# Input projection of a hybrid decoder step: moving the split of the next weight block from a block's beginning to behind its second tile

## The chip, the core and the metric

The kernel runs on one core of a Trainium2 chip. The metric is the device time of one execution in microseconds (us); smaller is better. TensorE (PE) does the matrix products, VectorE (DVE) and ScalarE (ACT) the element-wise work and the emptying of PSUM banks, GpSimd (POOL) some small element-wise work, and SyncE (SP) issues most DMAs.

## The reference

One inference step of a decoder layer for 512 prompt tokens and 8 x 8 sampled tokens that share the weights. What matters here is the first stage, with the part of the mixing that is woven into it:

```
h = rmsnorm(x, g_mix)                       # 576 rows of 1024
z = h @ w_in                                # 1024 -> 7 x 512
q_r, k_r, v_r, g_r, q_a, k_a, v_a = split(z)
q_a, k_a = rmsnorm per head
retention(q_r, k_r, v_r): chunks of 128 tokens, scores * decay, running state
group norm per head, times silu(g_r)
```

Windowed attention, the output projection, cross attention and a mixture of 32 experts follow, stage after stage.

## The kernel before

**The program.** `trunk_step` calls seven stages one after the other: `project_in`, `mix`, `project_middle`, `cross_attend`, `project_back`, `route` and `experts`. Each is a block with one instruction stream for each engine, in program order, tied together by semaphores alone. A stage ends when the streams of all engines have ended.

**The projection.** `project_in` and `project_back` both call `dense`. In `project_in` the weights have nb = 7 blocks of 512 columns, in the order gate, retention q, k, v, attention q, k, v, and the rows have nt = 5 tiles: four of 128 prompt rows and one of 64 sampled rows. A step k = 5 b + n is the product of tile n with block b. For a prompt tile PE does 8 chunks of three matmuls (lines 364 to 366: high x high, high x low, low x high), for the sampled tile 8 chunks of two (lines 361, 362). After each step PE runs the hook `tensor(pe, k)`, which holds the retention's own transposes and matmuls for that step.

**The split of a weight block.** A block of 2 MB arrives by DMA in one of two buffers (line 152; SP issues block b when all steps of block b - 2 are done). Then it is split in four parts: `split_w` on ACT copies the rounded high part (line 235), `split_w` on DVE subtracts it from the weight (line 309). PE waits for both before a block's first step (lines 357, 358).

**The order on ACT and DVE.** ACT goes through the steps with `finish(k)`: it waits for PE's product, for the sampled tile copies the lower half out (line 247) and waits for DVE's sum (line 328), stores the result to `z` (line 433) and runs the hook `scalar(act, b, n, ...)`. DVE runs the hook `vector(dve, b, n, ...)` for each step. Before the change both engines split block b + 1 when they come to the first tile of block b, ahead of that tile's own work. ACT therefore sits at the DMA's semaphore, with the stores of finished products behind it, and DVE sits behind ACT.

**The work around it.** In block 1 (retention q) and block 2 (retention k), DVE's hook multiplies each stored tile by decay weights (line 500). PE's hook transposes it one step later: in steps 6 to 15 PE waits for `weighted` before the four transposes of line 600, and the matmuls of the next step stand behind these in PE's stream. ACT's hook stores the transposed tile (line 487). At steps 5, 7, 9, 11 and 13 DVE's hook also runs `gate` (lines 586 to 589, a reciprocal among them). From step 16 on come the retention's scores, decays (line 509), outputs and states, its group norm (`centre`, `gate_out`), and in blocks 4 and 5 the per-head norm of attention q and k: ACT squares (line 469), DVE sums (line 549), POOL takes the root (line 687), DVE multiplies twice (lines 575, 576). The last of these multiplications releases SP (`ka_done`, line 748), which then issues the stores of lines 748 to 758 before its part of the stage is over. In step 20 POOL also makes `spread_v` (line 716), which PE needs in step 23, and from step 12 on the products rotate through three PSUM banks.

Of the kernel before, what the change touches and what calls it, by code (L numbers as in the profile page):

```python
# [125 lines left out]
def over(ap, n):  # L126

    k = len(ap.shape)
    return ap.unsqueeze(k).to_broadcast([*ap.shape, n])
# [26 lines left out]
def dense(nc, m, name, src, weights, tiles, store, hooks={}, gain=None, widths=None, junk_at=None, arrived=None, first=None, later=None, few_from=None):  # L156
# [7 lines left out]
    nt, nb = len(tiles), len(weights.blocks)  # L164

    def bank_of(k):
        return m.bank[k % (4 if few_from is None or k < few_from else 3)]
# [24 lines left out]
    with nc.Block() as block:  # L192
        @block.sync
        def _(sp):
            if first is not None:
                first(sp)
            for b in range(weights.sent, nb):
                if b >= 2:
                    sp.wait_ge(mm_done, (b - 1) * nt)
                weights.load(sp)  # L200
            if later is not None:
                later(sp, mm_done)
# [17 lines left out]
        @block.scalar  # L220
        def _(act):
            def norm(n):
                r = widths[n]
                arrived(act, n)
                if n >= 2:
                    act.wait_ge(sq_done, n - 1)
                act.activation(junk[n % 2][:r, :], src[:r, n, :], ACT.Square,
                               accum_out=m.stat[:r, n:n + 1]).then_inc(sq_done, 1)

            def split_w(b):  # L230
                act.wait_ge(loaded[b % 2], 16 * (b // 2 + 1))
                if b >= 2:
                    act.wait_ge(mm_done, (b - 1) * nt)
                for i in range(PARTS):
                    act.activation(wh[b % 2][:, part(i)], w[b % 2][:, part(i)], ACT.Copy).then_inc(wh_done, 1)  # L235

            def split_rows(n):
                if normed:
                    act.wait_ge(ht_done, 2 * n + 2)
                c = slice(n * P, n * P + NS) if sampled(n) else full(n)  # L240
                act.activation(hth[:, :, c], m.ht[:, :, c], ACT.Copy).then_inc(hth_done, 1)  # L241

            def finish(k):
                b, n = divmod(k, nt)
                act.wait_ge(mm_done, k + 1)
                if sampled(n):
                    act.activation(low_rows, eighths(bank_of(k)[NS:]), ACT.Copy).then_inc(low_out, 1)
                    act.wait_ge(summed, b + 1)
                if normed and b == 0:
                    act.wait_ge(rstd_done, n + 1)  # L250
                store(act, bank_of(k), b, n).then_inc(stored, 1)
                if "scalar" in hooks:
                    hooks["scalar"](act, b, n, stored, k)


            if "scalar_start" in hooks:
                hooks["scalar_start"](act)
            if normed:
                norm(0)
            split_rows(0)  # L260
            split_w(0)
            if normed:
                norm(1)
            split_rows(1)
            if normed:
                for n in range(2, min(4, nt)):
                    norm(n)
            for n in range(2, nt):
                split_rows(n)
                if n == nt - 1:  # L270
                    split_w(1)
                finish(n - 2)
                if normed and n + 2 < nt:
                    norm(n + 2)
            if nt == 2:
                split_w(1)
            for k in range(nt - 2, nb * nt):
                if k % nt == 0 and nt <= k < (nb - 1) * nt:
                    split_w(k // nt + 1)
                finish(k)  # L280
            if "scalar_end" in hooks:
                hooks["scalar_end"](act)

        @block.vector
        def _(dve):
            if normed:
                arrived(dve, 0)

            def scale_rows(n):
                r = widths[n]  # L290
                for j in range(2):
                    dve.wait_ge(turned, 2 * n + j + 1)
                    dve.tensor_tensor(m.ht[:, 4 * j:4 * j + 4, n * P:n * P + r],
                                      m.bank[4 + j][:].rearrange("p (c n) -> p c n", c=4)[:, :, :r],
                                      over(gain[:, 4 * j:4 * j + 4], r), ALU.mult).then_inc(ht_done, 1)

            def split_rows(n):
                dve.wait_ge(hth_done, n + 1)
                if sampled(n):
                    c = slice(SEQ, T)  # L300
                    dve.tensor_tensor(hth[:, :, T:TP], m.ht[:, :, c], hth[:, :, c].bitcast(F32), ALU.subtract).then_inc(htl_done, 1)
                    return
                dve.tensor_tensor(htl[:, :, full(n)], m.ht[:, :, full(n)], hth[:, :, full(n)].bitcast(F32),
                                  ALU.subtract).then_inc(htl_done, 1)

            def split_w(b):
                for i in range(PARTS):
                    dve.wait_ge(wh_done, PARTS * b + i + 1)
                    dve.tensor_tensor(wl[b % 2][:, part(i)], w[b % 2][:, part(i)], wh[b % 2][:, part(i)].bitcast(F32),  # L309
                                      ALU.subtract).then_inc(wl_done, 1)  # L310

            if normed:
                scale_rows(0)
                scale_rows(1)
            split_rows(0)
            split_w(0)
            for n in range(1, nt):
                if normed and n >= 2:
                    scale_rows(n)
                split_rows(n)  # L320
            for b in range(nb):
                if b + 1 < nb:
                    split_w(b + 1)
                for n in range(nt):
                    if sampled(n):
                        dve.wait_ge(low_out, b + 1)
                        o = eighths(bank_of(b * nt + n)[:NS])
                        dve.tensor_tensor(o, o, low_rows, ALU.add).then_inc(summed, 1)
                    if "vector" in hooks:
                        hooks["vector"](dve, b, n, stored, b * nt + n)  # L330
            if "vector_end" in hooks:
                hooks["vector_end"](dve)
# [2483 lines left out]
```

## Time and profile before

| | |
|---|---|
| time, median of 3 runs | 1072.06 us (1071.05 to 1072.9) |
| time of the profiled execution | 1069.88 us |
| its span, first to last instruction | 1068.0 us |
| PE matmul busy | 880.4 us, 82% |
| PE weight load busy | 623.4 us, 58% |
| DVE busy | 523.4 us, 49% |
| ACT busy | 349.1 us, 33% |
| POOL busy | 133.3 us, 12% |
| mean granted TensorE clock | 0.929 of full speed |
| projection's first product matmul to its last | 16.8 to 241.9 us |
| first matmul of the next stage | 244.25 us |

Times in the trace are counted from the first instruction. A busy share is an average over seven stages with different limits, so what a change of the first stage is worth is read in the stretch from 17 to 244 us.

### The profile page before, as it was taken

The numbers are of one execution on the slowest core, as the hardware profiler recorded it, in microseconds if no ns is written. First come the engines' busy times: TensorE is split into PE (matmuls) and PEld (weight loads), VectorE is DVE, ScalarE is ACT, GpSimd is POOL, SyncE is SP. The second block draws the span as 40 slices with busy tenths as digits, with TensorE's granted clock in tenths as the row PEclk, the third lists the DMA queues.
The fourth block names the chain that finished last, engine by engine and source line by source line (L and its number), as shares of the span: only waits on it lengthen the run. The fifth ranks groups of instructions, "written<-read, shape, count | busy, mean of one in ns | idle before, by whom it ended". The sixth has DMA issues, their size and how long they took to land. (4 is left out here: it accounts for less than half of the span.)

```text
span 1068.0 us, 14301 instructions
## 1 busy us (share of the span) xinstructions
PE 880.4 (82%) x5695; PEld 623.4 (58%) x5695; DVE 523.4 (49%) x866; ACT 349.1 (33%) x636; POOL 133.3 (12%) x153
## 2 busy tenths in 40 slices
PE   5988999997888875999999588799529997878790
PEld 4867888886655554887788466578523442233230
DVE  4466446755565554456645465452463333132335
ACT  4523323424455455556643234343200111010010
POOL 2000005460000000004213000000001111110100
PEclk9999999999999998999999799889758999898895
DMA  8102221448786729405242345554566999999957
GB/s 275 53 27 80 79 80 41 177 165 272 278 310 236 260 105 385 155 1 167 70 158 79 118 185 209 200 187 198 200 247 257 420 420 421 421 420 422 420 215 273
DMA packets 73221, 231.85 MB, mean 217 GB/s; under 512 B 22336, under 2 KB 22976, under 8 KB 58688
## 3 DMA queue, kind: packets, MB, share of 16 engines
q1 hardware_dynamic: 64032, 220.33, 54.2%
q0 software_dynamic: 4608, 9.45, 2.4%
q10 hardware_dynamic: 4512, 1.12, 0.5%
q8 instruction: 47, 0.77, 0.3%
q14 instruction: 22, 0.18, 0.1%
HBM read 219.47 MB, written 18.74 MB: 223 GB/s over the span
## 5 line engine op out<-in xcount | busy, mean ns | idle before, releaser
L2397 PE MATMUL bank<-gate_up,slot_rows_t 128*64 128x512 f32 x512 | 128.9, 661 | 25.8 <-DMA gate_up<-w_exp_up 23.9
L2397 PEld LDWEIGHTS bank<-gate_up,slot_rows_t 128*64 128x64 f32 x512 | 42.5, 151 | 110.0 <-issue 78.2
L2602 DVE TENSOR_TENSOR slot_rows_t<-bank,g_moe 128x512 f32<-128x512 f32 x32 | 20.7, 687 | 150.7 <-PE bank L2391 150.7
L364 PE MATMUL bank<-in_wh,in_hth 128*128 128x512 f32 x224 | 90.7, 405 | 3.2 <-DVE in_wl L309 3.2
L365 PE MATMUL bank<-in_wl,in_hth 128*128 128x512 f32 x224 | 88.8, 396 | 0.0
L366 PE MATMUL bank<-in_wh,in_htl 128*128 128x512 f32 x224 | 88.7, 396 | 0.0
L1369 PE MATMUL bank<-mid_wh,mid_hth 128*128 128x512 f32 x160 | 64.2, 401 | 5.5 <-DVE mid_wl L1535 5.5
L2411 PE MATMUL bank<-down,hidden_t 128*64 128x512 f32 x256 | 58.5, 597 | 8.4 <-issue 7.3
L2555 ACT ACTIVATE swish<-bank 128x256 f32<-128x256 f32 x16 | 6.1, 384 | 176.7 <-PE bank L2397 176.7
L1370 PE MATMUL bank<-mid_wl,mid_hth 128*128 128x512 f32 x160 | 63.4, 396 | 0.0
L1372 PE MATMUL bank<-mid_wh,mid_htl 128*128 128x512 f32 x128 | 50.8, 397 | 0.0
L364 PEld LDWEIGHTS bank<-in_wh,in_hth 128*128 128x128 f32 x224 | 43.1, 192 | 12.8 <-ACT in_hth L241 3.5
L366 PEld LDWEIGHTS bank<-in_wh,in_htl 128*128 128x128 f32 x224 | 43.0, 192 | 9.4
L365 PEld LDWEIGHTS bank<-in_wl,in_hth 128*128 128x128 f32 x224 | 43.1, 192 | 8.6
L934 PE MATMUL bank<-ident,k_part 128*128 128x128 f32 x320 | 42.5, 285 | 3.6 <-DVE window_k_t L1157 3.1
L934 PEld LDWEIGHTS bank<-ident,k_part 128*128 128x128 f32 x320 | 36.1, 145 | 12.6 <-issue 5.8
L309 DVE TENSOR_TENSOR in_wl<-in_w,in_wh 128x1024 fp32r<-128x1024 f32 x28 | 32.4, 1220 | 21.1 <-ACT in_wh L235 21.1
L433 ACT ACTIVATE z<-bank,stat 128x512 f32<-128x512 f32 (+1 forms) x35 | 23.7, 679 | 56.7 <-PE bank L366 47.1
L2411 PEld LDWEIGHTS bank<-down,hidden_t 128*64 128x64 f32 x256 | 20.2, 136 | 35.6 <-issue 35.6
L1535 DVE TENSOR_TENSOR mid_wl<-mid_w,mid_wh 128x1024 fp32r<-128x1024 f32 x32 | 39.0, 1279 | 2.9 <-ACT mid_wh L1394 2.9
L1369 PEld LDWEIGHTS bank<-mid_wh,mid_hth 128*128 128x128 f32 x160 | 30.7, 192 | 11.9 <-issue 5.7
L2344 POOL DMA_INDIRECT slot_rows<-moe_rows_dram,slot_token x16 | 16.4, 1028 | 152.3 <-PE bank L2391 124.3
(362 smaller groups left out, 1836.5 us busy)
## 6 DMA issues: line engine op xcount, KB each, us to landing
gate_up<-w_exp_gate SPq DMA_DIRECT2D x32, 1024.0 KB, 22.7
gate_up<-w_exp_up SPq DMA_DIRECT2D x32, 1024.0 KB, 24.2
down<-w_exp_down SPq DMA_DIRECT2D x32, 1024.0 KB, 24.0
in_w<-w_in SPq DMA_DIRECT2D x7, 2048.0 KB, 8.2
k_part<-cache_win_k SPq DMA_DIRECT2D x24, 512.0 KB, 5.3
v_part<-cache_win_v SPq DMA_DIRECT2D x24, 512.0 KB, 5.7
k_part<-cache_win_k SPq DMA_DIRECT2D x8, 1024.0 KB, 9.3
v_part<-cache_win_v SPq DMA_DIRECT2D x8, 1024.0 KB, 8.5
```

What stands on the lines that cost most here:

```text
L309: dve.tensor_tensor(wl[b % 2][:, part(i)], w[b % 2][:, part(i)], wh[b % 2][:, part(i)].bitcast(F32), ALU.subtract).then_inc(wl_done, 1)
L364: pe.matmul(o, hi, wh[b % 2][:, c, :], start=(c == 0), stop=False)
L365: pe.matmul(o, hi, wl[b % 2][:, c, :], start=False, stop=False)
L366: last = pe.matmul(o, lo, wh[b % 2][:, c, :], start=False, stop=(c == C8 - 1))
L433: return act.activation(z[ZB[b]][:rows(t), t, :], bank[:rows(t), :], ACT.Copy, scale=m.stat[:rows(t), 16 + t:17 + t])
L934: last = pe.transpose(m.bank[KEY_BANK[c]][:, q * P:(q + 1) * P], win.k[part][:, c - FC * part, q * P:(q + 1) * P], m.ident[:, :])
L1369: pe.matmul(o, hi, wh[:, c, :], start=(c == 0), stop=False)
L1370: last = pe.matmul(o, hi, wl[:, c, :], start=False, stop=(sampled(k) and c == C8 - 1))
L1372: last = pe.matmul(o, lo, wh[:, c, :], start=False, stop=(c == C8 - 1))
L1535: dve.tensor_tensor(M.lo[b][:, part(i)], M.w[b][:, part(i)], M.hi[b][:, part(i)].bitcast(F32), ALU.subtract).then_inc(wl_done, 1)
L2397: last = pe.matmul(bank[64 * h:64 * h + 64, :], B.xt[k % 2][:, c, 64 * h:64 * h + 64], B.gu[k % 3][h][:, :, c, :], start=(c == 0), stop=(c ...
L2411: last = pe.matmul(m.bank[4 + j][64 * h:64 * h + 64, :], B.hidt[n % 2][:, k, 64 * h:64 * h + 64], B.dn[n % 3][h][:, k, 512 * j:512 * j + 5 ...
```

## The change

ACT splits block b + 1 when it comes to the third tile of block b (behind `finish` of the second), for b from 1 to 5. DVE does its part at the same place of its own stream, behind the hook of the second tile and ahead of the third's. The split of block 1 stands where it stood: on DVE ahead of the loop, on ACT during block 0. The weight DMAs and their waits, PE's stream and all hooks are as before. `project_back` has two blocks, so that its order does not change.

```diff
@@ ACT
             for k in range(nt - 2, nb * nt):
-                if k % nt == 0 and nt <= k < (nb - 1) * nt:
+                if k % nt == 2 and nt <= k < (nb - 1) * nt:
                     split_w(k // nt + 1)
                 finish(k)
@@ DVE
                 split_rows(n)
+            if nb > 1:
+                split_w(1)
             for b in range(nb):
-                if b + 1 < nb:
-                    split_w(b + 1)
                 for n in range(nt):
+                    if n == 2 and 1 <= b < nb - 1:
+                        split_w(b + 1)
                     if sampled(n):
```

## Rows read from the trace of the kernel before

**Rows 1.** Windows of 20 us: PE, PEld, DVE, ACT, POOL busy, clock, DMA, GB/s

```profile
60.00:80.00 20.00, 17.55 (x76) 14.45 (x77) 14.53 (x14) 4.06 (x7) 0.00 (x0) 0.91 0.00 1
...
200.00:220.00 20.00, 20.00 (x90) 16.57 (x89) 17.51 (x23) 8.43 (x13) 9.81 (x9) 1.00 0.37 135
...
260.00:280.00 20.00, 16.38 (x216) 12.56 (x207) 11.74 (x29) 8.80 (x26) 0.00 (x0) 0.91 0.70 256
```

**Rows 2.** Waits of PE from 40 to 290 us: total, times, longest

```profile
PE bank L600 <- DVE z L500: 6.5, 2, 3.7
...
PE bank L883 <- PEq L192: 2.4, 1, 2.4
```

**Rows 3.** Timeline of PE: start, duration, line, idle before

```profile
58.39 0.39 PE L366 MATMUL bank<-in_wh,in_htl 128*128 128x512 f32 x1
62.45 0.83 PE L600 MATMUL bank<-ident,z 128*128 128x128 f32 x4 [3.67 <-DVE z L500]
...
70.04 0.60 PE L600 MATMUL bank<-ident,z 128*128 128x128 f32 x4
...
75.97 0.60 PE L600 MATMUL bank<-ident,z 128*128 128x128 f32 x4
...
86.10 0.46 PE L600 MATMUL bank<-ident,z 64*128 64x64 f32 x4
...
95.06 0.66 PE L600 MATMUL bank<-ident,z 128*128 128x128 f32 x4 [2.83 <-DVE z L500]
...
101.03 0.60 PE L600 MATMUL bank<-ident,z 128*128 128x128 f32 x4
...
112.27 0.48 PE L364 MATMUL bank<-in_wh,in_hth 128*128 128x512 f32 x1
...
190.93 0.39 PE L364 MATMUL bank<-in_wh,in_hth 128*128 128x512 f32 x1
...
216.32 0.39 PE L364 MATMUL bank<-in_wh,in_hth 128*128 128x512 f32 x1
```

**Rows 4.** Windows of 2 us, PE alone: busy, granted clock, DMA share, GB/s

```profile
62.00:64.00 2.00, 1.55 (x7) 0.70 0.03 8
64.00:66.00 2.00, 2.00 (x6) 0.50 0.00 0
...
94.00:96.00 2.00, 0.94 (x6) 1.00 0.03 8
```

**Rows 5.** Timeline of ACT: the split of block 2

```profile
56.06 3.90 ACT L235 ACTIVATE in_wh<-in_w 128x1024 fp32r<-128x1024 f32 x4 [5.36 <-DMA in_w<-w_in]
```

**Rows 6.** Timeline of DVE in blocks 1, 4, 5 and 6

```profile
57.16 4.63 DVE L309 TENSOR_TENSOR in_wl<-in_w,in_wh 128x1024 fp32r<-128x1024 f32 x4 [7.83 <-ACT in_wh L235]
61.71 0.68 DVE L500 TENSOR_TENSOR z<-z,ret_wq 128x512 f32<-128x512 f32 x1
...
67.48 0.69 DVE L500 TENSOR_TENSOR z<-z,ret_wq 128x512 f32<-128x512 f32 x1
70.96 0.69 DVE L500 TENSOR_TENSOR z<-z,ret_wq 128x512 f32<-128x512 f32 x1 [2.79 <-ACT z L433]
...
173.67 1.41 DVE L576 TENSOR_TENSOR z<-z,g_q 128x512 f32<-128x512 f32 x1
...
179.07 0.69 DVE L549 TENSOR_REDUCE head_sums<-scr 128x8 f32<-128x512 f32 x1 [3.27 <-ACT scr L469]
...
200.37 4.63 DVE L309 TENSOR_TENSOR in_wl<-in_w,in_wh 128x1024 fp32r<-128x1024 f32 x4 [4.15 <-ACT in_wh L235]
...
212.85 0.69 DVE L576 TENSOR_TENSOR z<-z,g_k 128x512 f32<-128x512 f32 x1
...
233.15 0.68 DVE L576 TENSOR_TENSOR z<-z,g_k 64x512 f32<-64x512 f32 x1
```

**Rows 7.** Timeline of POOL in step 20

```profile
172.05 4.92 POOL L716 TENSOR_TENSOR spread_v<-z,bmask 64x512 f32<-64x512 f32 x4
```

**Rows 8.** Timeline of SP's DMA issues at the stage's end

```profile
237.63 5.43 SPq L758 DMA_DIRECT2D o_rs<-state_s  x8
```

## The prediction

> **What bounds the kernel now.** I read the windows of 20 us first, to see which engine sets the pace of the projection. PE does: it is busy for all 20 us of 200 to 220, at full clock, and this holds from 17 to 242 us but for a few places. One of these is 60 to 80, where PE is busy for only 17.55 us and the granted clock is 0.91 [rows 1]. So only what PE waits for is worth anything here; DVE with 17.51 us and ACT with 8.43 us of 20 are not the limit.
>
> The list of PE's waits then names the places. Between 40 and 244 us PE waits for one thing in the middle of the stage: the transposes of line 600 wait twice for DVE's weighting of line 500, 6.5 us in all. The other entry, 2.4 us, is the change of stage [rows 2].
>
> The timeline of PE gives place and size. After step 6 the last matmul starts at 58.39 and the transposes only at 62.45; after step 11 they start at 95.06, with 2.83 us idle before [rows 3]. The timelines of ACT and DVE say why. ACT waits 5.36 us for the DMA of block 2, then copies from 56.06 for 3.90 us. DVE idles 7.83 us for that, subtracts from 57.16, and only then, at 61.71, weights tile 0 of block 1, whose product has long been done [rows 5, 6]. In block 2 it is the same, with the split of block 3.
>
> The first stall costs twice. After it the granted clock is 0.70 in 62 to 64 and 0.50 in 64 to 66, that is the 1.2 GHz level in place of 2.4; after the second it stays at 1.00 [rows 4].
>
> **The change part by part.** Nothing is removed: the twenty copies and twenty subtractions of blocks 2 to 6 stay, at their durations. No DMA moves in SP's stream. They move two steps down on ACT and DVE.
>
> *The stall after step 6.* The transposes of line 600 start 0.22 us after the last matmul where nothing holds them, so they could start at 58.61. They start at 62.45: 3.84 us. After the change line 500 of step 5 follows the store directly, near 54 us. The gate follows it: from one line 500 to the next through a gate takes 5.77 us (61.71 to 67.48) [rows 6]. Line 500 of step 6 then comes near 60, and its transposes are wanted at 64.5. This stall goes whole.
>
> *The slow stretch behind it.* Transposes to transposes, step 7 takes 62.45 to 70.04, 7.59 us; step 8, undisturbed, takes 70.04 to 75.97, 5.93 us [rows 3]. 1.66 us go.
>
> *The stall after step 11.* 86.10 to 95.06 is 8.96 us, against 5.97 us from 95.06 to 101.03 [rows 3]. 2.99 us go, if line 500 of step 10 is in time. Together 3.84 + 1.66 + 2.99 = 8.49 us.
>
> *What is late next.* Carry the transposes on from 58.61: 64.54, 70.47, then 10.13 us for steps 9 and 10 (75.97 to 86.10) to 80.60, 86.57, 92.50, and 98.43 after step 13. DVE: line 500 starts 0.92 us after the transposes of its own step (70.04 to 70.96), so that of step 11 starts at 87.49. The gate brings DVE to 93.26. Now the split of block 3 stands there, 4.55 us from its start to the next instruction (57.16 to 61.71): line 500 of step 12 starts at 97.81. The transposes after step 13 need it and start 0.74 us behind it (61.71 to 62.45), at 98.55, not 98.43. A new wait of 0.12 us. Its bounds are 0, if DVE gains that much, and a whole split with a clock step like the one above, 4.55 + 1.66 = 6.2 us; I take 0.12, because each duration in this sum has a row of its own.
>
> The same place in block 1 is clear. The split of block 2 can begin near 61 and end near 66, and the transposes after step 8 want line 500 of step 7 at 70.47.
>
> *Whether PE still gets its blocks in time.* This is the cover of the move. Block 2 is split near 66 and wanted near 75; block 3 at 97.8 and wanted at 112.27 - 8.4 = 103.9. In block 3 DVE finds the split between two decays (line 509), while PE is busy with step 17. In block 4 (old times from here on) the split falls behind the per-head norm of tile 0, at about 173.5 to 178.1 (estimate: line 576 of tile 0 ends at 175.1 now, and some 1.5 us sooner when no split stands ahead of it at 158.8). That is just the hole in which DVE waits 3.27 us for line 469 before 179.07; DVE goes on there as before, and block 5 is not wanted before 190.93. In block 5 DVE idles 4.15 us before the old split at 200.37. From its end, near 204.9, to the end of line 576 at 213.5 it does the work of steps 25 and 26, 8.6 us. This work now starts near 197 (estimate from when POOL has its root), waits a little for ACT's square of step 26, and the split follows at some 206.3 to 210.9; block 6 is wanted at 216.32 [rows 3, 6]. Five microseconds in hand, the smallest margin. The cost of all of these is 0; without the cover each us late is a us lost.
>
> Here a rule of the Trainium skill speaks against the change. The row first: line 576 takes 1.41 us at 173.67, while POOL's spread_v runs, and 0.69 us at 212.85 [rows 6, 7]. The page "SBUF — State Buffer", section "Who interferes with whom", says that a DVE instruction with two SBUF inputs and a GpSimd instruction that reads SBUF block each other, and whichever starts second waits. The subtraction has two such inputs, and in blocks 4 and 5 it now runs beside POOL. By the rows alone, a split stretched like line 576, by 1.41 / 0.69 = 2.04, takes 9.3 us: in block 5 it would end at 215.6, still 0.7 us before PE wants it. The sum is the same with and without.
>
> *The end of the stage.* PE, then ACT's last store, then the next stage: nothing here changes, if SP follows. SP may issue its stores only after DVE's last line 576, ends them 9.2 us later (233.15 + 0.68 to 237.63 + 5.43 = 243.06) [rows 6, 8], and the stage cannot end sooner. That line ends at 233.83 now. It gains at least the idle 4.15 us of block 5 on top of PE's 8.4, which puts it near 221.3 and SP's end near 230.5. The stage's new end, 244.25 - 8.4, is 235.9: 5 us in hand.
>
> *The sum.* 8.49 - 0.12 = 8.4 us. Every later stage starts from the end of the one before it, so all should move by this. The profiled execution becomes 1069.88 - 8.4 = 1061.5. It lies 2.2 us under the median of the runs, so for the median I forecast 1072.06 - 8.4 = 1063.7.
>
> **The rivals.**
>
> *The wait moves to step 13.* DVE comes to line 500 of step 12 with the split ahead of it, and by my sum with nothing in hand. For it: the margin is -0.12 us. Against: ACT is ready in time and no duration there varies much. Late by 1 to 6.2 us: 1064.7 to 1069.9. Chance 0.08.
>
> *SP holds the stage.* If the norms of block 5 did not come forward at all, SP would end at 243.06, and of the gain 0.9 us would be left: 1071.2. Against: the idle time before the old split. Chance 0.04.
>
> *Block 6 is late (slower).* The split now stands behind the chain DVE, POOL, ACT, DVE of steps 25 and 26. If it ends later than 216.32, PE stands at a block's beginning. It decides when it eats the whole gain: 5.4 us of margin and 8.4 us of gain, so 13.8 us late; 16 us late would give 1074.3. For it: the stretch beside POOL. Against: that stretch comes to 4.7 us. It is here that the Trainium skill's rule on the shared interface, in the section named above, would act. Chance 0.03.
>
> *Nothing is won, since PE's time returns elsewhere,* as waits behind line 487 or line 328 that are now hidden: 1072. I find no such place: the three banks from step 12 on are stored in time in every step that I carried through. Chance 0.03.
>
> **How the numbers follow.** The forecast has 0.82. The range has two more terms. A later stretch can gain or lose one low-clock stay when everything moves: 260 to 280 shows 0.91, that is 1.8 us of lost full-clock time [rows 1]. Runs differ by about 1 us from their median. 1063.7 - 1.8 - 0.9 gives 1061.0; 1063.7 + 1.8 + 1, with 1 us of the wait at step 13, gives 1067.5. Faster by over 0.2% (2.1 us; about what a measurement of this kernel can tell): the forecast, the first rival, and a little of the second, 0.91. Within 0.2%: 0.05. Slower: 0.04, the third rival and what I overlook.
>
> **What would show it.** Right: PE waits for line 500 no more than about 0.5 us in all, near 98.5; the clock is 1.00 from 62 to 68; DVE's split of block 2 starts near 61, behind two lines 500 and a gate; step 15 starts near 103.9, step 30 near 207.9 and the next stage near 235.9; SP's last store is issued before 232. Wrong: a wait of line 600 over 1 us at step 13, a wait of lines 364 or 365 for line 309 at steps 20, 25 or 30, or a stage that ends with SP. If the stage ends near 235.9 and the time is not near 1063.7, the gain was lost further down.

## The result and the profile after

The changed kernel takes 1058.36 us in the median of 4 runs (1057.4 to 1061.89), the kernel before 1072.48 us beside it (4 runs, 1071.05 to 1073.1). The ratio is 0.9876, 95% interval 0.9851 to 0.9901: by it 13.3 us faster, between 10.6 and 16.0 (the two medians lie 14.1 apart). A repeat with more runs (below) gives 0.990 [0.9878, 0.9921], 10.7 us. The forecast was 8.4 us and 1063.7 us; 1058.36 lies 2.6 us under the range. The direction and the places were right, the size was too small.

The profiled execution of the changed kernel takes 1058.07 us, its span 1056.0 us, and its mean granted clock is 0.931. Code lines behind the edit stand two lines further down: line 600 is now 602, 500 is 502, 364 to 366 are 366 to 368, 576 is 578, 716 is 718, 758 is 760, 883 is 885.

The windows of 20 us, in the columns of [rows 1]:

```profile
60.00:80.00 20.00, 20.00 (x97) 16.30 (x96) 15.61 (x14) 7.21 (x12) 2.09 (x2) 1.00 0.23 82
...
260.00:280.00 20.00, 16.51 (x265) 12.89 (x266) 11.04 (x28) 10.49 (x33) 0.00 (x0) 1.00 0.84 300
```

From 60 to 80 PE is now busy throughout, at full clock, and does 97 matmuls where it did 76. From 260 to 280, in the next stage, the clock is 1.00 where it was 0.91.

The waits of PE from 16 to 290 us, as in [rows 2] (us in total, times, longest):

```profile
...
PE bank L366 <- DVE in_wl L309: 3.2, 1, 3.2
PE bank L885 <- PEq L192: 2.4, 1, 2.4
...
```

The 6.5 us behind DVE's weighting are gone from the list. The first row shown is the wait for block 0's split at the stage's start, ahead of the window of [rows 2]; the second is the change of stage, as before. The rows left out belong to the next stage.

The timeline of PE, as in [rows 3]:

```profile
57.59 0.39 PE L368 MATMUL bank<-in_wh,in_htl 128*128 128x512 f32 x1
57.82 0.60 PE L602 MATMUL bank<-ident,z 128*128 128x128 f32 x4
...
97.39 0.39 PE L368 MATMUL bank<-in_wh,in_htl 128*128 128x512 f32 x1
97.77 0.66 PE L602 MATMUL bank<-ident,z 128*128 128x128 f32 x4
...
103.12 0.48 PE L366 MATMUL bank<-in_wh,in_hth 128*128 128x512 f32 x1
...
207.16 0.39 PE L366 MATMUL bank<-in_wh,in_hth 128*128 128x512 f32 x1
...
235.10 1.94 PE L885 MATMUL bank<-ident,z 128*128 128x128 f32 x8 [2.38 <-PEq L192]
```

After step 6 the transposes follow the last matmul by 0.23 us in place of 4.06. After step 13 they follow by 0.38: that is the new wait, 0.15 us. Step 15, step 30 and the next stage start at 103.12, 207.16 and 235.10, each 0.7 to 0.8 us ahead of the forecast. This execution had that lead at step 4 already (43.30 against 44.11 us), before anything of the edit acts.

Windows of 2 us, PE alone, as in [rows 4]; no low clock is left in either place:

```profile
62.00:64.00 2.00, 2.00 (x12) 1.00 0.00 0
64.00:66.00 2.00, 2.00 (x12) 1.00 0.00 0
...
92.00:94.00 2.00, 2.00 (x12) 1.00 0.00 0
```

The timeline of ACT, then that of DVE, as in [rows 5, 6]:

```profile
59.08 3.90 ACT L235 ACTIVATE in_wh<-in_w 128x1024 fp32r<-128x1024 f32 x4
```

```profile
53.29 0.69 DVE L502 TENSOR_TENSOR z<-z,ret_wq 128x512 f32<-128x512 f32 x1 [4.77 <-ACT z L435]
...
60.17 4.63 DVE L309 TENSOR_TENSOR in_wl<-in_w,in_wh 128x1024 fp32r<-128x1024 f32 x4 [0.41 <-ACT in_wh L235]
64.72 0.69 DVE L502 TENSOR_TENSOR z<-z,ret_wq 128x512 f32<-128x512 f32 x1
...
92.49 4.62 DVE L309 TENSOR_TENSOR in_wl<-in_w,in_wh 128x1024 fp32r<-128x1024 f32 x4
97.03 0.68 DVE L502 TENSOR_TENSOR z<-z,ret_wk 128x512 f32<-128x512 f32 x1
...
165.02 6.20 DVE L309 TENSOR_TENSOR in_wl<-in_w,in_wh 128x1024 fp32r<-128x1024 f32 x4
...
197.62 4.64 DVE L309 TENSOR_TENSOR in_wl<-in_w,in_wh 128x1024 fp32r<-128x1024 f32 x4
...
220.06 0.68 DVE L578 TENSOR_TENSOR z<-z,g_k 64x512 f32<-64x512 f32 x1
```

DVE weights tile 0 of block 1 (line 502, formerly 500) at 53.29, no longer at 61.71, and the split of block 2 starts at 60.17 with 0.41 us idle instead of 7.83. ACT finds the weights there: its copy waits for no DMA. Block 3's split starts at 92.49, block 6's ends at 202.26.

The timelines of POOL and of SP's issues, as in [rows 7, 8]:

```profile
161.95 5.90 POOL L718 TENSOR_TENSOR spread_v<-z,bmask 64x512 f32<-64x512 f32 x4
```

```profile
224.53 5.43 SPq L760 DMA_DIRECT2D o_rs<-state_s  x8
```

SP ends at 229.96, 5.1 us ahead of the next stage, and holds nothing.

**Where the 12.0 us between the two spans lie.** Taken between the same instructions of both timelines: 0.81 us ahead of step 4; 8.35 us from step 4 to the next stage (200.14 to 191.80); then -1.64, +1.54 and +2.38 us in three stretches of that stage, which reach from its start to its first line 899, from there to its first line 960, and from there to the stage after it, line 1369 (7.44 to 9.08, 16.63 to 15.09, 157.30 to 154.92; lines of the kernel before), and some 0.6 us behind it. The windows of 4 us show what such differences are. First the changed kernel, at the stage's start, then the one before in its middle:

```profile
236.00:240.00 4.00, 4.00 (x26) 0.69 0.87 278
```

```profile
376.00:380.00 4.00, 4.00 (x34) 0.60 1.02 430
```

PE is busy, but near the 1.2 GHz level in part of the window. The next stage has such stays in both kernels, at other places. So the profile confirms 8.35 us at the place of the edit, and leaves the question whether the rest belongs to the edit or to this one execution.

### The profile page after: what moved, and what is told of

Read it like the earlier page. It is cut to its first block and busy times, and to the rows that moved or that the text cites. A ratio compares the mean times of both kernels' runs of the same rounds, so it can differ in the third digit from the quotient of the medians.

```text
span 1056.0 us, 14301 instructions
## 1 busy us (share of the span) xinstructions
PE 875.7 (83%) x5695; PEld 620.4 (59%) x5695; DVE 525.3 (50%) x866; ACT 349.8 (33%) x636; POOL 137.6 (13%) x153
```

## The experiments

Theories. *A*: the edit wins the two stalls and what the clock does behind them; what a comparison shows beyond that is how often a low clock came by in its runs. A stretch at the lower level is called a stay below. *B*: the later stages themselves are shorter after the edit, by some lasting effect. *C*: the clock often falls behind the second stall too, unlike in the profile that the forecast went by. *D*: the moved splits of blocks 4 to 6, or the earlier stores, gain something themselves. Letters in the expectations stand for these, where an expectation does not say otherwise.

**The same two kernels again** (no edit).

> The changed kernel once more, with five rounds. Theory A: the edit itself wins 8.4 us, all of it between step 4 and step 12 of the projection, and the other 3.7 us by which the two profiled spans differ (12.0 less 8.35) are low-clock stays of TensorE that fell on other places in later stages. Then the start of the next stage less the end of step 4 is again 8.3 to 8.4 us shorter than before, and the later stages give a different sum of stays in this execution; the total gain may be anything from 7 to 14 us. Theory B: the edit wins about 13 us, the rest through a lasting effect on later stages (DMAs that run earlier or with less company). Then the gain is 12 to 14 us again and the same later stretches are shorter by the same amounts.

The changed kernel: 1061.1 us median (6 runs, 1057.98 to 1062.08), 0.990 [0.9878, 0.9921] of the 1071.64 us of the kernel before (23 runs, 1065.93 to 1076.01). That is 10.7 us [8.5, 13.1]. In this profile step 4 to the next stage takes 191.80 us again, but the whole 1061.41 us: two stretches of the next stage are 1.44 and 1.93 us longer than in the first profile of the same code (16.53 and 156.85 us).

> The kernel before, run as if it were a changed one. The ratio is 1.000 by every theory, and its interval shows what a comparison can tell. Theory A: its profile has low-clock stays at other places than the first profile of before, and stretches between them that are equal to 0.1 us; the span may differ from 1068.0 by up to 4 us. Theory B: the stretches of later stages are as long as in the first profile, to within 0.5 us.

1071.28 us (12 runs, 1067.82 to 1073.63), 1.0006 [0.9991, 1.0021]: no difference, as it should be. Its profile repeats the later stages of the first one (806.19 against 806.18 us), as B had it; the later profiles of the same kernel, in the table below, do not.

**The later stages put back to their old places.** Matmuls into a bank that nothing reads stand behind step 29, at full clock; 37 of them give back what the edit won, 10 a quarter.

```diff
                 if "tensor" in hooks:
                     hooks["tensor"](pe, k)
+                    if k == 29:
+                        for _ in range(37):
+                            pe.matmul(m.bank[4][:], hth[:, 0, full(0)], hth[:, 0, 0:512], start=True, stop=True)
...
+        if k == 29:
+            pe.wait_ge(s1_sum, H // 2)
```

(The second edit stands in PE's hook, so that the bank is free by then; with 10 in place of 37 the rest is the same. The kernel is called "37 matmuls" below.)

> The changed kernel with 37 extra matmuls of 512 columns on PE behind step 29 (into a bank that nothing reads any more): at 0.2265 us each they put 8.4 us of busy PE into the projection, so that every later stage starts when it started before the change, while the order of the splits stays changed. Theory A with stays that depend on when a stage starts: the time goes back to that of before, 1072, a ratio near 1.000. Theory A with stays that fall at random, and theory B: the changed kernel's time plus 8.4, 1066.8, a ratio near 0.995.

1068.39 us (12 runs, 1061.47 to 1070.17), 0.9957 [0.9936, 0.9978]: 4.6 us faster [2.4, 6.8], although in the profile step 4 to the next stage takes 200.18 us, as before the change. A time that goes back to that of before, as from stays that depend on when a stage starts, is out; the other outcome, 0.995, came. Yet by A and C hardly more should be left than what the slow stretch behind the second stall costs before's other runs, and more is left, as B has it. But behind the projection this profile is no shorter than before's (805.93 us against 806.18, table below). The mean clocks of the runs, behind the same table, say what the 4.6 us are.

> As the run with 37 extra matmuls, with 10: 2.27 us more of busy PE behind step 29. Theory A with stays that depend on when a stage starts: the time does not move by 2.27 us but by something else, between -2 and +6 us, as the stays fall. Stays at random, and theory B: 1058.4 + 2.3 = 1060.6, a ratio near 0.989.

1063.45 us (6 runs, 1055.44 to 1064.79), 0.9916 [0.9886, 0.9947]; the stretch is 194.06 us, 2.26 longer than in the changed kernel. The median grew by about that, too (1061.1 to 1063.45), as it should if a us at the end of the projection is a us of the whole; an interval of some 6 us doesn't test that closely. The run of 1055.44 us has a mean clock of 0.935, the others 0.926 to 0.931.

**One part alone.** Both engines move only the split that they do during block 1, that is of block 2 (first kernel), during block 2 (second) or during blocks 3 to 5 (third); the others stand at the beginning of their block. The cut shows the first kernel.

```diff
-                if k % nt == 2 and nt <= k < (nb - 1) * nt:
+                if k % nt == (2 if k // nt in (1,) else 0) and nt <= k < (nb - 1) * nt:
...
-                    if n == 2 and 1 <= b < nb - 1:
+                    if n == (2 if b in (1,) else 0) and 1 <= b < nb - 1:
```

> Only the split of block 2 is moved behind the second tile; blocks 3 to 6 are split where they were before. Theory A (the edit wins what the two profiles show between step 4 and the next stage, the rest is stays that fall at random): the stall after step 6 and the slow stretch behind it go, 3.84 + 1.66 = 5.5 us; the stall after step 11, 3.0 us, stays; ratio near 0.9949. Theory C (in most executions of the kernel before, other than the profiled ones, the clock also falls after the stall behind step 11, for some 1.5 us more): the same 5.5 us here, and runs whose mean granted clock is lower than that of the changed kernel by 0.001 to 0.002.

1063.91 us, 0.9942 [0.9922, 0.9962] of 1070.29 (26 runs): 6.2 us [4.1, 8.3], where 5.5 were expected. The first stall is gone, the second stands, and here the clock falls behind it, so that step 4 to the next stage takes 196.44 us in this profile. Timeline and windows of 2 us of PE:

```profile
89.54 0.99 PE L602 MATMUL bank<-ident,z 128*128 128x128 f32 x4 [3.04 <-DVE z L502]
```

```profile
90.00:92.00 2.00, 2.00 (x7) 0.50 0.00 0
92.00:94.00 2.00, 2.00 (x8) 0.72 0.00 0
94.00:96.00 2.00, 2.00 (x11) 1.00 0.00 0
```

> Only the split of block 3 is moved. Theory A: the stall after step 11 goes, 3.0 us, less about 0.1 at step 13; the stall after step 6 and its slow stretch stay; ratio near 0.9973. Theory C: 4.5 us, ratio near 0.9958, with a mean granted clock above that of the kernel before.

1064.78 us, 0.995 [0.9927, 0.9972]: 5.3 us [3.0, 7.8]. The first stall stands (3.71 us idle), the second is gone; step 4 to the next stage takes 197.28 us, 2.86 less than in the first profile of before. The gain lies above A's 2.9 us and near C's 4.5, but the interval all but reaches A's. The two parts together, 6.2 + 5.3 us, come to about the whole.

> Only the splits of blocks 4, 5 and 6 are moved; both stalls stay. Theories A and C: no change, ratio 1.000 within 0.002, since PE waits for none of these. Theory D (the unprofiled extra comes from blocks 4 to 6 or from stores that SP issues earlier): a gain of 2 to 3 us, ratio near 0.9975.

1067.95 us, 0.999 [0.9973, 1.0007]: no difference that the runs can tell, though D's 0.9975 lies just inside the interval. PE waits for the weighting 6.8 us, much as before (6.5), and the stretch takes 200.43 us: nothing of *D* is seen in the projection. The clocks below decide the rest.

**DVE alone moves;** ACT splits at the beginning of the block again.

```diff
-                if k % nt == 2 and nt <= k < (nb - 1) * nt:
+                if k % nt == 0 and nt <= k < (nb - 1) * nt:
```

> VectorE splits behind the second tile, ScalarE at the block's beginning as before. Line 500 then waits for ScalarE's store alone, which comes behind the DMA and the copies: at 59.87 instead of 54 us in block 1, with VectorE free. The transposes after step 6 start some 1.0 us sooner than before the change (61.4 instead of 62.45) and those after step 11 some 1.0 us sooner. Theories A and C: a gain of 2.0 us from the waits, and 1.66 us more if the shorter idle time, 2.7 us, leaves the clock up: 2.0 to 3.7 us, ratio 0.9965 to 0.998. If VectorE's place alone were what matters, the gain would be that of the whole change, 8.4 us or more.

1066.55 us, 0.9971 [0.9956, 0.9987]: 3.1 us [1.4, 4.7], within the 2.0 to 3.7 that A and C gave. ACT still waits for the DMA ahead of the store that DVE needs. The timeline of PE's transposes shows three shorter stalls in place of two:

```profile
61.21 0.66 PE L602 MATMUL bank<-ident,z 128*128 128x128 f32 x4 [2.42 <-DVE z L502]
...
77.91 0.66 PE L602 MATMUL bank<-ident,z 128*128 128x128 f32 x4 [0.58 <-DVE z L502]
...
91.14 0.66 PE L602 MATMUL bank<-ident,z 128*128 128x128 f32 x4 [1.03 <-DVE z L502]
```

The clock stays at 1.00 from 62 to 66 behind 2.42 us idle. So both engines have to move. ACT alone was not tried: DVE would wait at the block's beginning for a copy that ACT makes only behind tiles which wait for DVE.

**More profiles of the kernel before** (no edit), two beside the next pair and three later.

> A third profile of the kernel before. Its runs lie in two groups, 1065.9 to 1069.9 us with a mean granted clock of 0.928 to 0.931 and 1071 to 1073 with 0.925 to 0.927, and both profiles so far are of the first group. Theory C: in the second group the clock also falls after the stall behind step 11 (as it did after the same stall in the run with only block 2 moved), so that a profile with a mean clock of 0.926 shows line 600 of step 6 to line 605 as 46.5 to 46.7 us in place of 45.04 to 45.17. Theory A: that stretch is 45.0 to 45.2 in any profile, and a low mean clock comes from the mixing stage (next stage's start to the stage after, 181.2 to 181.4 so far) or later.

> As the look before, a fourth profile of the kernel before: theory C puts 1.5 us more between line 600 of step 6 and line 605 where the mean clock is near 0.926; theory A puts the difference into the mixing stage or later.

1071.2 and 1073.01 us. In the second the clock falls behind the second stall (after step 11), which in [rows 3, 4] it did not. Timeline and windows of 2 us of that profile:

```profile
94.71 0.66 PE L600 MATMUL bank<-ident,z 128*128 128x128 f32 x4 [2.93 <-DVE z L500]
```

```profile
96.00:98.00 2.00, 2.00 (x7) 0.53 0.00 0
98.00:100.00 2.00, 2.00 (x7) 0.61 0.00 0
100.00:102.00 2.00, 2.00 (x10) 1.00 0.00 0
```

Step 6 to step 13, that is line 600 after step 6 to line 605 (the transposes of the sampled queries behind step 13), takes 46.67 us there, 45.04 in the profile that the forecast went by.

**The end of the stage filled.** Nine matmuls into the unread bank behind the last product, so that PE does not stand while the stage changes; the wait in PE's hook is the same as with the 37.

```diff
             if "tensor_end" in hooks:
                 hooks["tensor_end"](pe)
+            if name == "in":
+                for _ in range(9):
+                    pe.matmul(m.bank[4][:], hth[:, 0, full(0)], hth[:, 0, 0:512], start=True, stop=True)
```

> The changed kernel with nine extra matmuls of 512 columns at the very end of PE's part of the projection, 2.04 us in the 2.38 us in which PE idles until the stage changes. The stage's end is set by ScalarE's last store and does not move. In both profiles of the changed kernel the clock falls right behind this idle time: from the next stage's first transposes to line 899 it takes 9.1 us in place of 7.45. Theory A: without that idle time the fall goes or moves: 9.1 becomes 7.45, and the time falls by 0 to 1.6 us against the changed kernel, depending on whether a stay then comes further on (15.09 becomes 16.6 behind it): ratio 0.988 to 0.990. Theory B, under which such stays don't make the difference: no change, 0.990.

1060.43 us, 0.9923 [0.9903, 0.9942] of 1069.24 (11 runs); the ratio lies above both expectations, since before's runs beside it were shorter than the 1071.64 us of the earlier ones. The idle time at the change of stage falls from 2.4 to 0.3 us, and the clock is now 1.00 in the window that had 0.69:

```profile
236.00:240.00 4.00, 4.00 (x38) 1.00 0.74 239
```

The first stretch of the next stage shrinks from 9.08 to 7.44 us. It is no gain over the changed kernel (1061.1 us in the repeat): the last of the three stretches, the middle of that stage takes 156.78 us in this profile, and of the changed kernel's two profiles one shows 154.92 and the other 156.85.

**One tile later:** `== 3` in place of `== 2` in both conditions.

> The split one tile later still, behind a block's third tile. Neither stall comes back, since lines 500 of steps 5, 6, 10 and 11 stand ahead of the split; the small wait at step 13 moves to the next step or goes. Block 6 would be split some 5 to 6 us later than in the changed kernel, 203 to 208, when PE wants it at 207.2: a wait of line 364 or 365 for line 309 of 0 to 3 us at step 30. The same time as the changed kernel, or up to 3 us more: ratio 0.989 to 0.993.

1061.74 us, 0.9933 [0.9913, 0.9953]. A new stall of 1.80 us comes at step 9, whose transposes now find line 502 of step 8 behind the split of block 2:

```profile
75.46 0.66 PE L602 MATMUL bank<-ident,z 128*128 128x128 f32 x4 [1.80 <-DVE z L502]
```

Block 6, split from 206.45 to 211.93, costs PE nothing though step 30 starts at 208.72: `product` waits for the four parts one by one, inside the first step and not ahead of it, and its matmuls on the last part come only at 212.79.

**What was left of the gap.** Three more profiles of the kernel before (the fifth to the seventh), and a second one of the kernel with 37 matmuls.

> The kernel before, a fifth profile. If the low clock behind the second stall is frequent, the stretch from the transposes after step 6 to those after step 13 takes 46.6 us and the granted clock behind the stall at step 11 is near 0.5; if it is rare, 45.0 to 45.4 us and 1.00. Later stages: within 4 us of the other profiles, at the same waits.

> The kernel before, a sixth profile. If the low clock behind the second stall is frequent, the stretch from the transposes after step 6 to those after step 13 takes 46.6 us; if it is rare, 45.0 to 45.4 us. With two of three new looks at 46.6 the mean price of the second stall rises by about 1 us; with none it rises by 0.2 us (one in seven).

> The kernel before, a seventh profile. The same two outcomes: 46.6 us from step 6 to step 13 with the clock low behind the second stall, or 45.0 to 45.4 us without.

> The changed kernel with 37 matmuls into an unread bank at the end of the projection, so that the later stages start where they did before; a second profile. If the later stages do not differ from before's, the stretch from the next stage's first matmul to the end lies among the seven profiles of before, and the total differs from them only by the projection; if the edit has a lasting effect on the later stages, that stretch is 2 to 4 us shorter than before's.

1066.17, 1066.95, 1070.7 and 1064.41 us. All profiles of the kernel before and those of the three others, in us, each figure the difference of two starts in the timelines (the last column but one from the next stage's first matmul to DVE's line 2662 near the end, two or more lines further down in the changed ones), with the mean granted clock of the execution:

```
profile                 whole     step 6 to 13   step 4 to next stage   next stage to end   clock
before, first          1069.88        45.04            200.14                806.18         0.929
before, second         1069.01        45.17            200.33                806.19         0.929
before, third          1071.20        45.36            200.52                808.03         0.927
before, fourth         1073.01        46.67            201.80                808.41         0.923
before, fifth          1066.17        45.25            200.38                802.69         0.930
before, sixth          1066.95        45.02            200.24                803.27         0.930
before, seventh        1070.70        46.34            201.34                807.50         0.926
changed, first         1058.07        40.53            191.80                803.17         0.931
changed, second        1061.41        40.53            191.80                807.37         0.928
37 matmuls, first      1068.34        40.54            200.18                805.93         0.929
37 matmuls, second     1064.41        40.53            200.16                800.85         0.933
```

Two of seven profiles of before have the slow stretch behind the second stall: from the transposes after step 11 to those after step 12 it is 7.60 us in the fourth (94.71 to 102.31) and 7.58 in the seventh (93.58 to 101.16), where [rows 3] have 5.97. *C* is true, but the case is the rarer one; 1.6 us in two of seven are worth 0.5 us in the mean. Behind the projection the same code varies by 5.7 us (802.69 to 808.41), and the changed kernel's 803.17 and 807.37 lie inside: nothing is seen of *B*. The column goes with the mean clock, whatever the kernel: at most 803.3 us from 0.930 up, about 806 at 0.929, 807.4 and more below. What makes that spread can be seen where a stretch is 1.6 us shorter in one execution than in another. At 620 us, the windows of 4 us of PE of the first profile of before, then of the fifth, which took 15.78 us from line 1754 to line 1779 (609.47 to 625.25) where the first took 17.40 (610.56 to 627.96):

```profile
612.00:616.00 4.00, 1.71 (x14) 0.97 0.54 222
616.00:620.00 4.00, 4.00 (x30) 0.60 0.00 0
```

```profile
612.00:616.00 4.00, 2.14 (x18) 1.00 0.26 107
616.00:620.00 4.00, 4.00 (x41) 1.00 0.40 114
```

PE waits there for the same lines, equally long within 0.1 us; only the clock is another.

The runs without a profile can be read the same way, for each has its mean clock on record. Twice (1 - clock) of a run's time is the time that it spent at the lower level: 147 to 167 us in the 78 runs of the kernel before that have a clock. Over these runs each us more of it goes with 0.45 us more of the whole (correlation 0.90). The table takes the means of the runs that were compared with each other, in us; "clock" under the gain is what the time at 1.2 GHz accounts for at 0.45, "left" is the rest, and "waits" is what PE waits less by the timelines (3.82 us after step 6, 2.99 after step 11, less 0.15 at step 13), with the added matmuls taken off:

```
runs                          time      clock   at 1.2 GHz    gain    clock    left   waits
before, 23 runs              1071.31   0.9264     157.7
changed, the repeat's 6      1060.59   0.9288     151.0      10.72     3.04    7.68    6.66
37 matmuls, 12               1067.24   0.9304     148.5       4.08     4.14   -0.06   -1.72
before, 26 other runs        1070.00   0.9272     155.8
only block 2 moved, 8        1064.15   0.9289     151.4       5.85     2.00    3.85    3.82
only block 3 moved, 7        1064.86   0.9293     150.6       5.14     2.34    2.79    2.84
only blocks 4 to 6, 12       1068.71   0.9286     152.7       1.28     1.42   -0.14    0.00
```

So the kernel with 37 matmuls owes its whole gain to the clock, and so do the runs with blocks 4 to 6 moved: *D* falls. The two stalls taken alone are worth what PE waits less, to 0.1 us, and the clock adds 2.0 to 2.3 us to each. Only the changed order as a whole does better than waits and clock together, by 1.0 us and, with the 37 matmuls, by 1.7; the intervals of both comparisons reach over 2 us either way.

## Why the prediction was right in place and off in size

**What bounds the kernel, and the stalls after steps 6 and 11.** Right. Of the forecast's terms, 3.84 + 1.66 + 2.99 - 0.12, the profile shows 3.82 from step 4 to the transposes after step 6 (18.34 to 14.52 us) and 4.51 from there to step 13 (45.04 to 40.53), where 1.66 + 2.99 - 0.15 is 4.50. The sum is 8.35 us against 8.4. Each stall taken alone brings its part, within the width of its interval, and the other blocks bring none.

**The new wait at step 13.** Right: 0.15 us, forecast 0.12. The rival that put a larger wait there fell. With the split one tile later, a wait of that kind at step 9 cost 1.80 us.

**Blocks 4 to 6.** Nothing is late, as forecast. The margin was worked out too small: the forecast, and the description of the split ahead of it, ask for the whole split at step 30's first matmul, but `product` waits part by part, and the last part is wanted 4.07 us later (208.72 to 212.79 in the kernel with the split one tile later). For the changed kernel that is 202.26 against 207.16 + 4.07 = 211.23, 9 us in hand, not 5. Block 5's split took 6.20 us beside POOL in place of 4.63, and spread_v 5.90 in place of 4.92 [rows 7]. The two overlap from 165.02 to 167.85, 2.83 us, and lose 1.57 + 0.98 = 2.55 us together; the Trainium skill's "SBUF — State Buffer", section "Who interferes with whom", by which such a pair blocks each other, agrees with that. But the split was stretched by 1.34, not by line 576's 2.04, and the split of block 6, on which the rival rests, not at all (4.64 us): beside it POOL had only work on 128x8 elements. The rival fell, and PE waits for neither.

**The end of the stage.** Right: SP ends at 229.96 (forecast 230.5), and the next stage starts 5.1 us later.

**The step that failed: the low clock, in the forecast's sum and in its range.** The forecast took one execution's clock for the kernel's. In the sum, "after the second it stays at 1.00" holds in five of seven profiles; in the other two the stall costs 1.6 us more, a term that the sum put at nothing. The mean over seven is 200.68 - 191.80 = 8.9 us. In the range, "one low-clock stay", 1.8 us, and "about 1 us" from run to run were the terms for everything behind the projection. Measured, that part alone spreads over 5.7 us, and the runs of the kernel before reach from 1065.7 to 1076 us, with mean clocks of 0.929 to 0.931 in the six shortest of 78 and 0.922 to 0.925 in the six longest. The three times of before that the forecast started from lie within 1.9 us of each other, and made the spread look small.

**What this makes of the miss.** Of 13.3 us measured first, 8.9 are the projection's, shown by timelines. The repeat's 10.7 us [8.5, 13.1] contains 8.9; its median of 1061.1 us would lie in the range. That the difference of 2.6 us between the two comparisons is the draw of four runs each is the likeliest reading. On the changed kernel's side the clocks bear it out: its first four runs have a mean of 1059.0 us with 148.3 us at the lower level, the repeat's six 1060.6 us with 151.0, and 2.7 us at 0.45 are 1.2 of those 1.6 us. For the four runs of before beside them no clocks are on record, so that their share is argued, not shown. What is shown to be wrong in the sum is 0.5 us; the rest of the miss falls on the range, which left too little for what four runs can draw.

**What stays open.** The kernel with 37 matmuls is 4.6 us [2.4, 6.8] faster than before with a projection that is only 0.5 us shorter than the mean of before (200.68 against 200.18). The mean clocks show that its runs spend less time at the lower level, and that this makes up the gain. Why they do is only in part known: the stay behind the first stall, which all seven profiles of before have, is gone. That a lasting effect of the changed order, *B*, brings the rest, or the 1.0 and 1.7 us above, is not excluded. But the groups of runs of the kernel before differ in the same way with no edit at all: 157.7 us at the lower level in the 23 runs, 153.6 in the 11. No version tried was faster than the changed kernel by more than the measurement can tell.

## What to carry to other kernels

Where an engine feeds PE small work on time and makes bulk work for later, put the bulk work behind the small work, and work out for each part of it when PE wants it: here two steps later cost 0.15 us, three steps 1.8 us. Price a stall of PE twice, with and without the slow stretch behind it, and read the granted clock there in several profiles before taking one of the two. And before giving a range, compare the stretches that the edit does not touch over several executions of the same kernel: their spread is the width that the range needs.

## What was not expected of the hardware

Nearly the same idle time of PE had the clock fall in one execution and not in another. In the kernel before it fell behind 2.87 us (seventh profile) and 2.93 us (fourth) of idle time after step 11, and stayed at 1.00 behind 2.83 to 3.15 us in the five others. The seventh profile, timeline and windows of 2 us:

```profile
93.58 0.66 PE L600 MATMUL bank<-ident,z 128*128 128x128 f32 x4 [2.87 <-DVE z L500]
```

```profile
94.00:96.00 2.00, 2.00 (x9) 0.70 0.00 0
96.00:98.00 2.00, 2.00 (x6) 0.50 0.00 0
```

With the first stall removed it fell behind 3.04 us; after step 6, behind 3.57 to 3.79 us, it fell in all seven profiles of that kernel. A stay cost about 1.6 us in each of the places looked at: behind the second stall (7.58 and 7.60 against 5.97 us), at the change of stage (9.08 against 7.44) and at 620 us (17.40 against 15.78). Stretches of PE therefore differ between executions in steps of that size, at unchanged waits, while one without a stay (from PE's line 654 to its line 643, some 124 to 183 us in the kernel before, 59.48 or 59.49 us) agrees to 0.01 us in all profiles.
